# Sliding attention of a three-block kernel: squares, stick-breaking scaling and low parts on GpSimd, the last query tile ahead of the norm, repeated table loads left out

## The chip, the core and the metric

One core of a Trainium2 chip runs the whole program. The metric is the device time of one execution in microseconds (us), the median of three runs. The engines are TensorE (PE: matmuls and, beside them, weight loads), VectorE (DVE), ScalarE (ACT), GpSimd (POOL), and SyncE (SP), which issues the DMAs. Each engine works through its own instructions in order and waits on semaphores that others count up.

## What is computed

Three transformer blocks follow each other on 1024 tokens of width 1024. The change lies in the third, between its two attentions and the output projection. Cut to that:

```
def stick_breaking_attention(q, k, v):          # 8 heads of 64, causal
    z = q k^T * scale
    attn = exp(log_sigmoid(z) + suffix sums of log_sigmoid(-z))
    return attn v

def sliding_window_attention(q, k, v, sinks, rel_bias):   # 8 heads of 64, window 128
    logits = q k^T * scale + bias               # blocks of 128 queries x 256 keys
    m = max(max(logits), sink)
    p = exp(logits - m)
    denom = sum(p) + exp(sink - m)
    return (p / denom) v

def hybrid_mixer(h, ...):
    q_sb, k_sb, v_sb, q_sw, k_sw, v_sw = split(h @ w_in)
    sb_out = stick_breaking_attention(q_sb, k_sb, v_sb)
    swa_out = sliding_window_attention(q_sw, k_sw, v_sw, sinks, rel_bias)
    merged = concat([rms_norm(sb_out, sb_norm_g), rms_norm(swa_out, swa_norm_g)])
    return merged @ w_out                       # rms_norm: y * rsqrt(mean(y^2) + eps) * g
```

All of it is float32. A matmul of full precision is made of three of reduced precision: an operand is split into a high part (a rounded copy) and a low part (what is left), and high x high, high x low and low x high are summed. So every weight tile and every tile that enters a projection is split: ACT writes the high part, another engine subtracts it for the low part.

## The kernel before

Activations lie transposed: 128 features in the partitions, 1024 tokens along the row. Each engine has a class that writes its whole program by hand, in order; a wait is `q.wait_ge(*on(event))`, and an event is told by `.then_inc(*to(event))`.

The stick-breaking attention runs first. Its output, four tiles `y[0..3]` of 128x1024 (a pair of heads each), its squares summed in `n6_acc`. Then come 32 steps of sliding attention, four pairs of heads times eight blocks of 128 queries; step s is pair s // 8, block s % 8. In PE's `attention` a step is: `window_scores(s)` (four matmuls, L1292, into one of two pairs of PSUM banks), `window_turn(s - 2)` (transposes of the probabilities, L1302, one bank), `window_out(s - 3)` (products with the values, L1315). Between these three, a few matmuls of a background projection are placed (`run(rest, n)`, L1169): it makes the queries of the pairs to come (tiles `wq` 2 and 3, 48 matmuls each). A generator, `background`, holds them; a tile needs PSUM banks 2 and 3, which the consumer named in its job must have emptied.

The others follow the same steps. DVE: `window_max(s)` (bias and maximum, L3358, then two small instructions, L3362 and L3363, for the exponentials' bias and the sink's difference), `window_probabilities(s - 1)` (L3370, L3372, and L3375 twice: division by the sum). ACT: `window_exp(s)` (L2208, L2209), `window_turn(s - 2)` (the copy out of PSUM, L2218), `window_out(s - 3)` (every second step: eviction of 256 columns into `y[p + 4]`, L2225). Into these sequences other work is put at given steps:

- ACT step 11 and 22: `queries("wq", 2)` and `("wq", 3)` (L2122), which empty the background's banks, each followed by the high part of the next weight tile (L1338); DVE makes that tile's low part (L2418) at its steps 11 and 22.
- PE step 12: the mean of the stick-breaking squares (`means`), also into banks 2 and 3; ACT step 12: its `rsqrt`, a load of the table of functions (L1344), then Ln and Exp for both halves (L1347, L1350), into `y[7]`. The background's tile for pair 3 starts in the same PE step and waits for `act_n6_rstd`.
- DVE steps 23 to 26: scaling of `y[0..3]` by that rsqrt and the gain in one instruction (L2433); ACT steps 23 to 26: high part of each (L2181); DVE steps 24 to 27: low part (L2439).
- DVE from step 4 on: `window_squares`, on every second step a square and a sum of 256 columns (L3342, L3344; for the first pair the square alone, L3335), for the second norm.

After the steps, PE's `mix_out("3", ...)` begins the output projection with a pair of weight tiles (`project_pair`, L611). It takes the eight k tiles of its input in order: k = 0 and 1 (stick-breaking part, 24 matmuls), then the mean of the sliding squares (`window_mean`, L670), then k = 2 and 3, then k = 4 to 7 (sliding part, which ACT and DVE scale and split meanwhile in `window_norm`). The third matmul group of each k waits for its low part.

GpSimd has no work in this stretch; its program holds two runs of sums, one in the second block (L3677) and one at the end (L3683).

## Time and profile before

| | us |
|---|---|
| median of three runs | 3004.44 |
| lowest and highest | 3003.07, 3008.26 |
| the profiled execution | 3006.02 |
| its span, first to last instruction | 3004.5 |
| PE, DVE, ACT, POOL busy | 2873.4, 1931.1, 1311.4, 33.3 |
| granted clock of TensorE, mean | 0.986 of 2.4 GHz |

The profile is one execution. Its rows give the start of an instruction from the span's start, its duration, its engine, line and operation, what it writes and reads, and in brackets how long the engine was idle before it and which instruction released it. Matmuls are pipelined, so the shown durations of neighbours overlap; the distance between two starts says more.

### The profile page before, as it was taken

How to read it: one execution, taken by the hardware profiler on the slowest of the kernel's cores; microseconds unless marked ns; L12 is line 12 of the kernel's file. 1: busy time of each engine (PE TensorE's matmuls, PEld its weight loads, DVE VectorE, ACT ScalarE, POOL GpSimd, SP SyncE). 2: the span in 40 equal slices, each digit the busy share in tenths (PEclk: the TensorE clock that was granted, in tenths of full speed). 3: DMA queues.
4: the chain of work that ended last, by engine and by line, in shares of the span. 5: the costliest groups of instructions: out<-in, count | busy, mean ns of one | idle time of the engine just before them, and what ended most of it. 6: DMA issues, size and time to landing. Idle time of an engine off the chain costs nothing.

```text
span 3004.5 us, 35740 instructions
## 1 busy us (share of the span) xinstructions
PE 2873.4 (96%) x14310; PEld 2231.6 (74%) x14310; DVE 1931.1 (64%) x2887; ACT 1311.4 (44%) x2093; POOL 33.3 (1%) x29
## 2 busy tenths in 40 slices
PE   8999999999999997999999989999899999999998
PEld 7787787788888885777766767665566788888886
DVE  5443439776777777776784664667666755555576
ACT  4223425334443446454547454556543433323335
POOL 0000000000000002000000000000000000000001
PEclk9999999999999999999999999999989999999999
DMA  4211111111111111111010111000001111111112
GB/s 158 76 56 41 37 49 36 56 43 57 56 52 47 57 57 36 37 41 42 29 42 22 42 36 36 22 15 29 29 17 41 42 57 51 55 50 57 56 50 77
DMA packets 49986, 141.73 MB, mean 47 GB/s; under 512 B 12918, under 2 KB 16798, under 8 KB 49694
## 3 DMA queue, kind: packets, MB, share of 16 engines
q1 hardware_dynamic: 49822, 139.45, 14.8%
q8 instruction: 114, 1.87, 0.3%
q14 instruction: 50, 0.41, 0.0%
HBM read 135.16 MB, written 9.77 MB: 48 GB/s over the span
## 4 chain that ended last, share of the span: by engine, by line
PE 78%; DVE 11%; ACT 6%; issue 4%; POOL 0%; DMA 0%; SPq 0%; DVEq 0%; ACTq 0%; POOLq 0%
PE psum L907 24%; PE psum L578 16%; PE psum L983 13%; PE psum L1169 11%; PE psum L611 3%; PE psum L675 2%; PE psum L1251 1%; PE psum L1278 1%; PE psum L1106 1%; PE psum L1085 1%; PE psum L670 1%; PE psum L723 1%; DVE mlp_ta L2750 1%; DVE residual L2433 1%; ACT sb_left L2188 1%
## 5 line engine op out<-in xcount | busy, mean ns | idle before, releaser
L2338 ACT ACTIVATE w_hi<-w_raw 128x512 fp32r<-128x512 f32 x280 | 174.9, 625 | 320.6 <-DVE w_raw L3599 195.3
L2917 DVE TENSOR_TENSOR residual<-residual,psum 128x1024 f32<-128x1024 f32 x160 | 194.4, 1220 | 126.8 <-PE psum L983 126.8
L907 PE MATMUL psum<-h_hi,w_hi 128*128 128x512 f32 x640 | 249.1, 389 | 0.1
L907 PE MATMUL psum<-h_hi,w_lo 128*128 128x512 f32 x640 | 249.0, 389 | 0.0
L907 PE MATMUL psum<-h_lo,w_hi 128*128 128x512 f32 x640 | 248.9, 389 | 0.0
L578 PE MATMUL psum<-h_hi,w_hi 128*128 128x512 f32 x752 | 240.7, 401 | 6.9 <-DVE w_lo L2418 3.6
L578 PE MATMUL psum<-h_hi,w_lo 128*128 128x512 f32 x752 | 232.5, 390 | 0.0
L578 PE MATMUL psum<-h_lo,w_hi 128*128 128x512 f32 x752 | 232.1, 390 | 0.0
L3630 DVE TENSOR_TENSOR w_lo<-w_raw,w_hi 128x512 fp32r<-128x512 f32 x280 | 192.1, 686 | 36.4 <-ACT w_hi L2338 36.2
L2418 DVE TENSOR_TENSOR w_lo<-w_raw,w_hi 128x1024 fp32r<-128x1024 f32 x104 | 126.9, 1221 | 136.5 <-ACT w_hi L1338 136.1
L983 PE MATMUL psum<-mlp_act_hi,w_hi 128*128 128x512 f32 x640 | 199.1, 392 | 8.8 <-DVE residual L2917 6.8
L1169 PE MATMUL psum<-h_hi,w_lo 128*128 128x512 f32 x576 | 203.6, 413 | 0.0
L1169 PE MATMUL psum<-h_hi,w_hi 128*128 128x512 f32 x576 | 195.1, 418 | 5.0 <-ACT y L1350 2.4
L983 PE MATMUL psum<-mlp_act_hi,w_lo 128*128 128x512 f32 x640 | 197.9, 391 | 0.0
L983 PE MATMUL psum<-mlp_act_lo,w_hi 128*128 128x512 f32 x640 | 197.5, 390 | 0.0
L907 PE MATMUL psum<-mlp_t_hi,w_hi 128*128 128x512 f32 x480 | 188.4, 392 | 0.1
L907 PE MATMUL psum<-mlp_t_lo,w_hi 128*128 128x512 f32 x480 | 186.9, 389 | 0.0
L907 PE MATMUL psum<-mlp_t_hi,w_lo 128*128 128x512 f32 x480 | 186.8, 389 | 0.0
L1169 PE MATMUL psum<-h_lo,w_hi 128*128 128x512 f32 x576 | 185.0, 400 | 0.0
L578 PEld LDWEIGHTS psum<-h_hi,w_hi 128*128 128x128 f32 x752 | 139.7, 188 | 42.3 <-issue 11.3
L578 PEld LDWEIGHTS psum<-h_lo,w_hi 128*128 128x128 f32 x752 | 141.4, 188 | 30.0
L578 PEld LDWEIGHTS psum<-h_hi,w_lo 128*128 128x128 f32 x752 | 141.4, 188 | 30.0
(452 smaller groups left out, 5573.6 us busy)
## 6 DMA issues: line engine op xcount, KB each, us to landing
w_raw<-in_weights SPq DMA_DIRECT2D x228, 512.0 KB, 3.6
residual<-in_x_t SPq DMA_DIRECT2D x8, 512.0 KB, 9.7
out_t<-residual SPq DMA_DIRECT2D x16, 256.0 KB, 2.0
rel_copies<-rel_rows SPq DMA_DIRECT2D x8, 480.0 KB, 6.0
na_bias<-rel_copies SPq DMA_DIRECT2D x8, 240.0 KB, 4.4
band_copies<-band_rows SPq DMA_DIRECT2D x8, 192.0 KB, 6.2
ret_rotary<-in_rotary SPq DMA_DIRECT2D x1, 1024.0 KB, 12.6
swa_bias<-band_copies SPq DMA_DIRECT2D x4, 256.0 KB, 2.9
```

The lines of the kernel that those rows point to most:

```text
L578: ins = self.pe.matmul(out[:, s], w[:, k, at:at + P], src(k, low)[:, s], start=(k == 0 and part == 0), stop=(k == n_k - 1 and part == 2))
L611: ins = pe.matmul(out[j][:, s], w[:, k, :], self.h(k, low)[:, s], start=(n == 0 and part == 0), stop=(n == KD - 1 and part == 2))
L670: self.pe.matmul(out[:, s], self.m.c(ones), src[:, s], start=True, stop=True).then_inc(*self.to(*told, half))
L675: ins = self.pe.transpose(out[:, b * P:(b + 1) * P], src[:, at:at + P], self.m.c("ident"))
L723: ins = pe.matmul(out[:, s], w[:, k, :], self.h(k, low)[:, s], start=(k == 0 and part == 0), stop=(k == KD - 1 and part == 2))
L907: ins = self.pe.matmul(out[bank[j]], w[:, k, :], x(k), start=(j in emptied and k == 0 and part == 0), stop=(k == 3 and part == 2), skip_gr ...
L983: ins = self.pe.matmul(out[:, s], w, x[:, k, s], start=(k == 0 and part == 0), stop=(k == 1 and part == 2))
L1169: ins = self.pe.matmul(out[:, s], w[:, k, :], self.h(k, low)[:, s], start=(k == 0 and part == 0), stop=(k == KD - 1 and part == 2))
L2338: ins = self.act.activation(dst, src, ACT.Copy)
L2418: self.dve.tensor_tensor(self.m.w_lo[:, n % 2, :], self.m.raw[:, n % 2, :], self.m.w_hi[:, n % 2, :].bitcast(F32), ALU.subtract).then_inc( ...
L2917: self.dve.tensor_tensor(x, x, self.m.place["down", t, n], ALU.add).then_inc(*self.to("dve_down", t, n))
L3630: ins = self.dve.tensor_tensor(lo, src, hi.bitcast(F32), ALU.subtract)
```

## The change

On ACT the table load ahead of the two rsqrts is left out (`loaded=True`); the first goes to a buffer of its own, `n6_rstd`, from ACT's step 12 to 19. PE places eight background matmuls in a step instead of six, begins with step 2 instead of 3, starts the last query tile at step 10, and makes the mean of the stick-breaking squares at step 18, after that tile. ACT empties the query tiles at steps 9 and 17 and takes the high parts of `y[0..3]` at steps 22, 25, 28 and 31; DVE splits the weight tiles at steps 10 and 18.

GpSimd gets a program of its own for the 32 steps, `window`: the squares and sums of the sliding output, all but the last pair, which stays on DVE; the scaling of `y[0..3]`, now in two instructions, by the rsqrt and by the gain; and the low parts of `y[0..3]`. A new wait stands ahead of `window_mean` on PE (GpSimd's sums of the last pair) and ahead of the second rsqrt on ACT (GpSimd's low parts).

```diff
 class TensorProgram:                       # mix_out, attention, window_mean
+        first_half = "pool_y_lo3" if block == "3" else "dve_y_lo" + block
...
-        TURN, OUT, VTOK, MEAN = 2, 3, 5, 12
+        TURN, OUT, VTOK, MEAN, WQ3 = 2, 3, 5, 18, 10
...
                 self.means(out, "mean512", m.n6_acc, "pe_n6_mean")
+            elif step == WQ3:
                 rest = self.background([(sb_tile("wq", 3), 2, ("act_wq", 3))])
-            elif step >= 3 and step != MEAN + 1:
-                self.run(rest, 3)
+            self.run(rest, 4)
             if TURN <= step < PAIRS * NCH + TURN:
                 self.window_turn(step - TURN)
-            if step >= 3 and step not in (MEAN, MEAN + 1):
-                self.run(rest, 3)
+            self.run(rest, 4)
...
     def window_mean(self):
+        for n in range(1, NCH - 2, 2):
+            self.q.wait_ge(*self.on("pool_wtotal", PAIRS - 1, n))
 class ScalarProgram:                       # attention, window_norm
-            if step == 11:
+            if step == 9:
                 q.wait_ge(*on("pe_wscore", 0, NCH - 1))
                 self.queries("wq", 2)
                 self.split_up_to(B3 + 18)
-            elif step == MEAN:
-                self.rsqrt(m.place[("pe_n6_mean",)], m.y[:, 7, :], EPS, ("pe_n6_mean",), ("act_n6_rstd",))
-            elif step == 22:
+            elif step == 17:
                 q.wait_ge(*on("pe_wscore", 1, NCH - 1))
                 self.queries("wq", 3)
                 self.split_up_to(B3 + 19)
-            elif 23 <= step < 27:
-                k = step - 23
-                q.wait_ge(*on("dve_n6_scaled", k))
+            elif step == 19:
+                self.rsqrt(m.place[("pe_n6_mean",)], m.n6_rstd, EPS, ("pe_n6_mean",), ("act_n6_rstd",), loaded=True)
+            elif step in N6_HIGH:
+                k = N6_HIGH.index(step)
+                q.wait_ge(*on("pool_n6_scaled", k))
                 act.activation(m.h_hi[:, k, :], m.y[:, k, :], ACT.Copy).then_inc(*self.to("act_y_hi3", k))
...
     def window_norm(self):
-        self.rsqrt(m.place[("pe_n7_mean",)], m.y[:, 0, :], EPS, ("pe_n7_mean",), ("act_n7_rstd",))
+        for k in range(4):
+            q.wait_ge(*on("pool_y_lo3", k))
+        self.rsqrt(m.place[("pe_n7_mean",)], m.y[:, 0, :], EPS, ("pe_n7_mean",), ("act_n7_rstd",), loaded=True)
 class VectorProgram:                       # attention
-            if step >= OUT:
-                self.window_squares(step - OUT)
+            if step == PAIRS * NCH + OUT - 1:
+                self.last_squares()
...
-            elif step == 11:
+            elif step == 10:
                 self.split_up_to(B3 + 18)
-            elif step == 22:
+            elif step == 18:
                 self.split_up_to(B3 + 19)
-            if 23 <= step < 27:
-                ...                        # scaling of y[k], L3279
-            if 24 <= step < 28:
-                ...                        # low part of y[k], L3282
+N6_HIGH = (22, 25, 28, 31)
 class PoolProgram:
+    def window_squares(self, p, n):
+        m, q, s = self.m, self.q, slice((n - 1) * CH, (n + 1) * CH)
+        y, square = m.y[:, p + 4, s], m.square[:, 0:BAND]
+        q.wait_ge(*self.on("act_wout", p, n))
+        if p == 0:
+            self.pool.tensor_tensor(m.total[:, s], y, y, ALU.mult).then_inc(*self.to("pool_wtotal", p, n))
+            return
+        ...                                # waits for the sum before it
+        self.pool.tensor_tensor(square, y, y, ALU.mult).then_inc(*self.to("pool_wsquare", p, n))
+        q.wait_ge(*self.on("pool_wsquare", p, n))
+        self.pool.tensor_tensor(m.total[:, s], m.total[:, s], square, ALU.add).then_inc(*self.to("pool_wtotal", p, n))
+    def window(self):
+        ...
+        for step in range(PAIRS * NCH):
+            p, n = divmod(step, NCH)
+            if n % 2 and step < PAIRS * NCH - 1:
+                self.window_squares(p, n)
+            if step + 4 in N6_HIGH:
+                k = N6_HIGH.index(step + 4)
+                y = m.y[:, k, :]
+                q.wait_ge(*on("act_n6_rstd", 1))
+                self.pool.tensor_tensor(y, y, m.n6_rstd[:], ALU.mult).then_inc(*to("pool_n6_normed", k))
+                q.wait_ge(*on("pool_n6_normed", k))
+                self.pool.tensor_scalar(y, y, m.v("sb_norm_g_3", k), None, ALU.mult).then_inc(*to("pool_n6_scaled", k))
+            if step + 3 in N6_HIGH:
+                self.low(N6_HIGH.index(step + 3))
+    def low(self, k):
+        self.q.wait_ge(*self.on("act_y_hi3", k))
+        self.pool.tensor_tensor(m.h_lo[:, k, :], m.y[:, k, :], m.h_hi[:, k, :].bitcast(F32), ALU.subtract).then_inc(
+            *self.to("pool_y_lo3", k))
```

## Rows read from the trace of the kernel before

**Rows 1.** The page, part 1: busy time, share of the span and instructions of each engine.
```profile
PE 2873.4 (96%) x14310; PEld 2231.6 (74%) x14310; DVE 1931.1 (64%) x2887; ACT 1311.4 (44%) x2093; POOL 33.3 (1%) x29
```
**Rows 2.** Stretches: busy PE, PEld, DVE, ACT, POOL (instructions), clock, DMA share, GB/s.
```profile
2130.00:2140.00 10.00, 5.49 (x36) 3.04 (x36) 6.88 (x32) 7.53 (x15) 0.00 (x0) 1.00 0.00 0
...
2180.00:2190.00 10.00, 6.99 (x34) 4.18 (x34) 9.76 (x30) 5.92 (x17) 0.00 (x0) 0.50 0.00 0
2190.00:2200.00 10.00, 7.74 (x40) 4.39 (x40) 9.34 (x39) 6.15 (x20) 0.00 (x0) 0.50 0.01 2
```
**Rows 3.** Timeline of PE: start, duration, engine, line, operation, [idle before <- releaser].
```profile
2098.44 0.70 PE L1292 MATMUL psum<-swa_k,sb_q 64*128 64x256 f32 x4
...
2107.56 0.70 PE L1292 MATMUL psum<-swa_k,sb_q 64*128 64x256 f32 x4
...
2110.79 0.70 PE L1292 MATMUL psum<-swa_k,sb_q 64*128 64x256 f32 x4
...
2140.42 1.19 PE L1169 MATMUL psum<-h_hi,w_hi 128*128 128x512 f32 x2 [2.38 <-ACT y L1350]
...
2166.55 0.70 PE L1292 MATMUL psum<-swa_k,sb_q 64*128 64x256 f32 x4
...
2168.35 0.70 PE L1292 MATMUL psum<-swa_k,sb_q 64*128 64x256 f32 x4
...
2176.38 1.11 PE L1302 MATMUL psum<-common,swa_p 128*128 128x128 f32 x4 [4.40 <-ACT swa_pt L2218]
...
2209.30 0.73 PE L611 MATMUL psum<-h_hi,w_hi 128*128 128x512 f32 x2
```
**Rows 4.** Timeline of DVE, the maxima of steps 12 and 13.
```profile
2133.26 0.48 DVE L3358 CUSTOM_DVE_ANT_0 swa_p<-psum,swa_bias,swa_sinks 128x256 f32<-128x256 f32 x1
...
2135.26 0.47 DVE L3358 CUSTOM_DVE_ANT_0 swa_p<-psum,swa_bias,swa_sinks 128x256 f32<-128x256 f32 x1
```
**Rows 5.** Timeline of ACT, the query tile, both table loads and a high part.
```profile
2128.55 0.51 ACT L2208 ACTIVATE swa_p<-swa_p,swa_stat 128x256 f32<-128x256 f32 x1 [1.30 <-DVE swa_stat L3363]
...
2130.12 1.01 ACT L2122 ACTIVATE sb_q<-psum 128x1024 f32<-128x1024 f32 x1
...
2136.40 1.28 ACT L1344 ACT_TABLE_LOAD   x1
...
2177.57 1.06 ACT L2181 ACTIVATE h_hi<-y 128x1024 fp32r<-128x1024 f32 x1 [1.25 <-DVE y L2433]
...
2215.94 0.69 ACT L1347 ACTIVATE y<-psum,common 128x512 f32<-128x512 f32 x1 [4.84 <-PE psum L670]
```
**Rows 6.** Groups of DVE in 2091 to 2210 | busy us, mean ns | idle before.
```profile
L3375 DVE TENSOR_SCALAR swa_p<-swa_p,swa_stat 128x256 f32<-128x256 f32 x56 | 17.2, 350 | 1.0
...
L2433 DVE SCALAR_TENSOR_TENSOR y<-y,vectors 128x1024 f32<-128x1024 f32 x4 | 5.1, 1277 | 0.0
L3342 DVE TENSOR_TENSOR attn_square<-y 128x256 f32<-128x256 f32 x12 | 5.0, 418 | 2.0 <-ACT y L2225 2.0
...
L2439 DVE TENSOR_TENSOR h_lo<-y,h_hi 128x1024 fp32r<-128x1024 f32 x4 | 4.9, 1217 | 0.0
```
**Rows 7.** Groups of POOL in the whole span, columns as in rows 6.
```profile
L3683 POOL TENSOR_TENSOR l_sq<-l_sq,l_sq 128x512 f32<-128x512 f32 x10 | 12.9, 1291 | 1827.0 <-ACT l_sq L2370 1826.6
```
**Rows 8.** Timeline of DVE and POOL in the second block's sums, in order of time.
```profile
1132.93 1.18 DVE L2874 TENSOR_TENSOR norm_acc<-norm_acc,norm_buf 128x512 f32<-128x512 f32 x1
...
1133.81 1.45 POOL L3677 TENSOR_TENSOR norm_acc<-norm_acc,norm_buf 128x512 f32<-128x512 f32 x1 [0.25 <-ACT norm_buf L1741]
...
1134.63 1.18 DVE L2874 TENSOR_TENSOR norm_acc<-norm_acc,norm_buf 128x512 f32<-128x512 f32 x1
```
**Rows 9.** DVE's instructions on one tile, norm_acc: min/median/max ns, first and last start.
```profile
L2874 DVE TENSOR_TENSOR norm_acc<-norm_acc,norm_buf x14: 1153/1179/1374, 1127.7 to 1151.1; 128x512 f32<-128x512 f32 x14
...
L2680 DVE TENSOR_TENSOR norm_acc<-norm_acc,norm_buf x2: 684/684/685, 444.5 to 451.1; 128x512 f32<-128x512 f32 x2
...
L3151 DVE TENSOR_SCALAR norm_acc<-residual,vectors x1: 753/753/753, 1678.3 to 1678.3; 128x1024 f32<-128x1024 f32 x1
```

More of the change, by code:

```diff
@@ L799, in mix_out @@
         self.n_acc = 0
-        self.project_pair(lambda k: ("act_y_hi" + block, k), lambda k: ("dve_y_lo" + block, k), (add, 0), (add, 1),
-                          between, parts)
+        first_half = "pool_y_lo3" if block == "3" else "dve_y_lo" + block
+        self.project_pair(lambda k: ("act_y_hi" + block, k), lambda k: (first_half if k < 4 else "dve_y_lo" + block, k),
+                          (add, 0), (add, 1), between, parts)
         for n in range(2, KD):
@@ L2125, in attention @@
     def attention(self):
-        TURN, OUT, MEAN = 2, 3, 12
+        TURN, OUT = 2, 3
         act, q, m, on = self.act, self.q, self.m, self.on
@@ L3376, in window_probabilities, with last_squares @@
         ins.then_inc(*to("dve_wprob", p, n))
-    def window_squares(self, step):
-        p, n = divmod(step, NCH)
-        if n % 2 == 0:
-            return
+    def last_squares(self):
+        p, n = PAIRS - 1, NCH - 1
         m, s = self.m, slice((n - 1) * CH, (n + 1) * CH)
         self.q.wait_ge(*self.on("act_wout", p, n))
-        self.add_square(m.total[:, s], m.y[:, p + 4, s], p == 0, ("dve_wsquare", p, n), ("dve_wtotal", p, n),
-                        ("dve_wtotal", p - 1, n))
+        self.q.wait_ge(*self.on("pool_wtotal", p, n - 2))
+        self.add_square(m.total[:, s], m.y[:, p + 4, s], False, ("dve_wsquare", p, n), ("dve_wtotal", p, n),
+                        ("pool_wtotal", p - 1, n))
     def window_norm(self):
@@ L3669, in __init__ @@
         self.q, self.pool, self.m, self.on, self.to = Queue(nc.gpsimd), nc.gpsimd, mem, s.on, s.to
+    def window_squares(self, p, n):
[5 more added lines that the diff above has]
+            return
+        if (p, n) == (1, 1):
+            q.wait_ge(*self.on("dve_sacc", PAIRS - 1, STICK_DONE[-1]))
+        else:
+            q.wait_ge(*(self.on("pool_wtotal", p, n - 2) if n > 1 else self.on("pool_wtotal", p - 1, NCH - 1)))
+        self.pool.tensor_tensor(square, y, y, ALU.mult).then_inc(*self.to("pool_wsquare", p, n))
+        q.wait_ge(*self.on("pool_wsquare", p, n))
+        self.pool.tensor_tensor(m.total[:, s], m.total[:, s], square, ALU.add).then_inc(*self.to("pool_wtotal", p, n))
+    def window(self):
+        m, q, on, to = self.m, self.q, self.on, self.to
+        q.wait_ge(*on("pe_sz", PAIRS - 1, len(STICK) - 1))
+        q.wait_ge(*on("dve_sprob", PAIRS - 1, len(STICK) - 1))
+        for step in range(PAIRS * NCH):
[12 more added lines that the diff above has]
+    def low(self, k):
+        m = self.m
+        self.q.wait_ge(*self.on("act_y_hi3", k))
+        self.pool.tensor_tensor(m.h_lo[:, k, :], m.y[:, k, :], m.h_hi[:, k, :].bitcast(F32), ALU.subtract).then_inc(
+            *self.to("pool_y_lo3", k))
     def program(self):
@@ L3677, in program @@
                 self.pool.tensor_tensor(total, total, self.m.n3_square(k, half), ALU.add).then_inc(*self.to("pool_n3_acc", k, half))
+        self.window()
         for half in range(2):
```

9 lines of the change are left out of this document (1 added, 8 removed).

## Prediction, made before the result was known

> **What bounds the kernel now.** I read the page first: TensorE (PE) is busy 96% of the span [rows 1], so an edit counts only where PE waits. The edits lie between the first score matmuls of the sliding attention and the first matmul of the output projection (L611, 2209.30) [rows 3]. The table by stretches shows where PE waits there: 5.49 of 10 us busy in 2130 to 2140, 6.99 and 7.74 in 2180 to 2200, and there the clock is 0.50, the lower level, 1.2 GHz [rows 2]. The timeline of PE gives the pace. A step with six background matmuls takes 3.23 (2107.56 to 2110.79), one without 1.80 (2166.55 to 2168.35), so one costs 0.24 and a step with eight takes 3.70 [rows 3]. VectorE (DVE) has 2.00 of its own work in a step, from one L3358 to the next with nothing between them [rows 4], so with background work PE sets the pace, and without it the chain scores, maximum (DVE), exponentials (ACT), scaling (DVE), transposes (PE), copy (ACT). ACT works strictly in order; what it waits for holds the next step's exponentials. After L611 PE has no gap until 2250, since its 72 first matmuls cover the second norm; I expect no change there.
>
> **The change up to step 22.** Both kernels issue the same PE work between the scores of step 2 (2098.44) and those of step 22 (2166.55): 96 background matmuls in 12 steps of eight instead of 16 of six, and one mean. Only waits differ. Before they are about 8.9: 68.1 less 59.2 of work (20 steps at 1.80 less 1.4 for narrow or partial ones, 96 x 0.24, some 1.8 for the mean); the one in the rows is 2.38, behind the rsqrt, before 2140.42 [rows 3]. After I count 7.4: 1.5 at step 10 and 1.3 at step 18, where PE needs the banks that ACT empties (L2122, 1.01, behind exponentials and a copy that take 1.57, 2128.55 to 2130.12) [rows 5]; 2.4 and 0.9 behind the rsqrt at step 19, whose table load (1.28, L1344) is gone but whose four passes, from its end at 2137.68 to the 2140.42 of PE, stay [rows 3, 5]; 1.3 in small ones. Scores of step 22 so come **1.3 to 1.5 earlier**, at 2165.2; I take 1.3. The second dropped load is worth nothing: ACT idles 4.84 behind it, waiting for the mean [rows 5]. The split of the next two weight tiles moves up with the queries on ACT and DVE, and frees the load buffer earlier, so SP's 512 KB loads start earlier; the DMA engines are all but idle in the stretches shown (0.00 to 0.01) [rows 2], so I cost them at nothing; a load that met another would be hidden by the two tiles in hand. The query tile's bank wait of 4.40 before 2176.38 [rows 3] falls away later on; that is in the comparison below, which takes the old stretch whole.
>
> **What leaves DVE.** 12 squares at 0.42, as many sums and four first squares of the same width (less one pair that stays), four scalings at 1.28 and four low parts at 1.22 [rows 6]: about 21 us, of which the scalings and low parts lay in steps 23 to 28, where DVE was busy 9.76 of 10 us [rows 2].
>
> **What GpSimd (POOL) pays.** The trace shows one form of it, 128x512 with two inputs: 1.29 alone [rows 7]. The form of the sums beside it on DVE takes 0.684 alone (L2680) and 1.15 to 1.37 in all 14 cases while POOL works (L2874) [rows 9]. The pairs say why: POOL's 1133.81 + 1.45 ends at 1135.26, DVE's 1134.63 + 1.18 at 1135.81, so DVE's read starts when POOL's ends; and POOL's end is 1.15 behind the end of the DVE instruction before it (1132.93 + 1.18 = 1134.11) [rows 8]. **One works at a time**, in both directions. Of POOL's 1.30, then, 1.15 is reading and 0.15 is not: 2.25 ns a column. Estimates from that: 0.73 for 256 columns, 2.45 for 1024 (in proportion 0.65 and 2.6). The multiplication by the gain (128x1024, one tensor) isn't shown on POOL. It lies between DVE's 0.75 for the same form (L3151) [rows 9] and 2.45; I take 1.3, about half the two-input price for half the inputs. So a square and its sum cost 1.55, a scaling 3.8 (3.2 to 4.9), a low part 2.45.
>
> The Trainium skill, page "GPSIMD Engine Reference", section "Engine selection", advises against this kind of move: elementwise work with two inputs is about 2x slower there than on VectorE, and one-input work runs at about line rate. The rows agree for two inputs (1.29 against 0.684); by the page the gain pass would be nearer 0.9, and the sum below about 1 us lower.
>
> Which DVE instructions of a step wait? L3363 and L3370 read two SBUF tensors like L2874. L3375 reads one, but its form takes 0.75 for 1024 columns (L3151) where two inputs take 1.22 (L2439), 0.35 and 0.42 at 256 (L3375, L3342) [rows 6, 9]: per us it draws about as much from SBUF as those with two inputs, so I put it with L2874, the nearest row. L3358 reads one tensor in SBUF and one in PSUM and waits for nothing, as L2881 does beside POOL.
>
> The Trainium skill, page "SBUF — State Buffer", section "SBUF: two separate sides", states the exclusion for instructions with two SBUF inputs and for those in a 2-port mode, held for the whole instruction. By that L3375 waits and the first case below holds; no run here shows that half of it.
>
> **From step 22 to the projection.** POOL's queue is square, scaling, low part by step, and each square waits for an eviction on ACT three steps on. So the scaling for the high part of step 25 stands behind a square that ACT releases only in step 24, and that of step 31 behind one of step 30; ACT waits for it in front of the next exponentials. At the lower clock:
> - Scores 22 to the end of the first high part: 6.3 (transposes and products at 1.1 each, as at 2176.38 [rows 3], exponentials and copy 1.6, eviction 0.4, high part 1.06 (L2181) [rows 5]).
> - First round, to the second high part: the low part holds L3363 and L3375 of steps 23 and 24, so ACT's eviction comes 6.7 later; then square 1.55, scaling 3.8, 0.45 of turns for DVE, high part 1.06: 13.6.
> - Second: low part plus rest of a step 2.8, exponentials to eviction 2.0, POOL 5.8, and 0.9 in which ACT's own step 28 is late, high part 1.06: 12.6.
> - Third: as the first, with the square of step 25 ahead of the low part: 7.0 + 5.6 + 1.06 = 13.6.
> - Last transposes, copies and products to L611: 3.7.
>
> The sum is 49.8, against 42.75 before (2166.55 to 2209.30); less the 1.3, **5.7 later**. At the higher clock (2.4 GHz) PE's 1.1s become 0.66 and the sum falls to about 1.2 later. Before, an idle of 4.40 was followed by 0.50 in 2180 to 2200 [rows 2, 3]; after has two such idles, behind the scalings for steps 25 and 31, and no background matmuls. If it is still low at L611, the first matmuls cost 1.5 more, as the ones after 2140.42 did (1.19 for two against 0.73 at 2209.30) [rows 3]. I take **+5.0**. GpSimd's squares of steps 1 to 17 I cost at nothing: 0.73 holds DVE at most twice in two steps of 3.70, in which DVE works 2.0 each; in the light steps 8, 9 and 16 to 18 that cover is thin, 0.5 each.
>
> **Added waits.** PE's mean now waits for POOL's last square: low part and square end 4.2 behind the last high part, the mean is issued 3.7 + 5.4 behind it; 72 matmuls queue there, with 4.9 in hand. ACT's second rsqrt waits for the low parts (2.5), also covered. POOL has nothing else queued until 2974.
>
> **The rivals.**
> 1. *Only two-tensor instructions wait for POOL*; L3375 doesn't. The rounds become 11.6, 9.7 and 10.4, the end 3.2, and L611 comes at about 2205 at the higher clock, 2209 at the lower: take 2 earlier, 3002.4. For: [rows 9] show two inputs alone. Against: L3375's rate.
> 2. *POOL runs beside DVE at no loss, or at half the price*: ACT then hardly waits, steps of 2.3 to 3.15 over nine steps: 6 to 9 earlier, 2997. It decides if a scaling costs under 2.5. Against: all 14 rows of L2874.
> 3. *POOL sets the pace entirely*: the gain pass costs 2.45 and every DVE instruction loses its turn to POOL again. Three rounds at 1.15 more, the turns 1.5, the slow start of the projection 1.5 : 11 later, 3015. It decides where ACT waits at all three of steps 25, 28 and 31.
> 4. *The early part doesn't do what I count*: each of the two emptied banks costs 2.4, the size of the idle before 2140.42, instead of 1.5 and 1.3: 2 later, 3011.4. That lies within the range of the others, so it has no chance of its own.
>
> **How the numbers follow.** The profiled execution took 3006.0 (span 3004.5), 1.6 above the median of the three runs, 3004.44; +5.0 makes 3011.0 of it, 3009.4 of the median. Chances: forecast 0.42, first rival 0.24, second 0.19, third 0.15. 0.2% is 6.0 us, about what a measurement of this kernel can tell from no change. The forecast's own range (3005.6 to 3011.6) has a third above 3010.4; with the third rival, slower is 0.31. Same: the rest of the forecast, the first rival, some of the second: 0.49. Faster: most of the second and an edge of the first: 0.20. Leaving out a tenth on each side: 2997 to 3015.
>
> **What would show it.** Right: ACT's L2181 waits 4 to 5 us on POOL at steps 25 and 31; DVE's L3363, L3370 and L3375 end behind POOL's ends, with times over 1 us; clock 0.50 from about 2165 to L611; POOL's 1024-wide passes near 2.45. Wrong: L3375 stays at 0.35 beside POOL (first rival); no wait at L2181 (second); PE waits at the mean of the total (a wait that I called covered); a clock of 1.00 throughout.

## The result, and the profile after

The changed kernel takes 3012.83 us (median of 11 runs, 3009.76 to 3014.54). The kernel before took 3007.43 in the same comparison. The ratio is 1.0020, with a 95% interval of 1.0012 to 1.0029: **6.0 us slower, between 3.6 and 8.7**. One run of the kernel before took 7310.65; the ratio goes by the others. The prediction was 5.0 slower. The time came out as forecast; the working behind it did not hold in several steps, and their errors had opposite signs, so the agreement is in part luck. The experiments below show which steps.

The profiled execution took 3014.54 us (span 3013.2), 1.7 above its median. In the lines below, names of lines have moved with the change: the maxima L3358 are now L3353, L3362, L3363, L3370 and L3375 are now L3357, L3358, L3365 and L3370, ACT's high parts L2181 are now L2184, and the projection L611 is now L612.

Part 1 of the page of the changed kernel (busy time, share of the span and instructions of each engine):

```profile
PE 2876.8 (95%) x14310; PEld 2235.9 (74%) x14310; DVE 1931.4 (64%) x2853; ACT 1308.5 (43%) x2091; POOL 80.7 (3%) x67
```

GpSimd took over 47 us of work (80.7 against 33.3) [rows 1], and 34 instructions left VectorE, yet VectorE is as busy as before: 1931.4 against 1931.1 us. That is one half of the case: on VectorE, what left was replaced by waiting, which the profile counts as busy. The other half is ACT, which waits for GpSimd.

The timeline of PE of the changed kernel: the scores of steps 2, 22 and 31, the longest wait, and the first matmul of the projection (start, duration, engine, line, operation, idle before).

```profile
2099.67 0.70 PE L1293 MATMUL psum<-swa_k,sb_q 64*128 64x256 f32 x4
...
2168.13 0.70 PE L1293 MATMUL psum<-swa_k,sb_q 64*128 64x256 f32 x4
...
2202.82 0.70 PE L1293 MATMUL psum<-swa_k,sb_q 64*128 64x256 f32 x4
...
2213.01 1.12 PE L1303 MATMUL psum<-common,swa_p 128*128 128x128 f32 x4 [4.61 <-ACT swa_pt L2221]
...
2215.96 1.21 PE L612 MATMUL psum<-h_hi,w_hi 128*128 128x512 f32 x2
```

Against [rows 3], step 2 to step 22 takes 68.46 us instead of 68.11, and step 22 to the projection 47.83 instead of 42.75. The second stretch splits at the scores of step 31, which stood at 2202.35 before. Two tables of stretches show it (busy time of PE, PEld, DVE, ACT, POOL with instructions, then the clock and the DMA share), first of the kernel before, then of the changed one:

```profile
2166.55:2202.35 35.80, 24.64 (x140) 14.47 (x139) 30.10 (x115) 20.40 (x60) 0.00 (x0) 0.62 0.05 16
2202.35:2209.30 6.95, 5.03 (x51) 3.23 (x49) 5.16 (x22) 5.10 (x16) 0.00 (x0) 1.00 0.00 0
```

```profile
2168.13:2202.82 34.69, 24.33 (x141) 14.49 (x139) 29.91 (x97) 17.60 (x59) 28.58 (x18) 0.66 0.00 1
2202.82:2215.96 13.14, 6.81 (x50) 4.57 (x49) 6.99 (x18) 5.84 (x17) 9.88 (x7) 0.65 0.00 0
```

From the scores of step 22 to those of step 31 the change even gains 1.1 us; behind them it loses 6.2 (13.14 against 6.95). VectorE is busy 36.9 us in the two stretches together, against 35.3, though it has no scaling, no low part and only the last square left. What it does instead is in its groups, of the stretch 2166 to 2210 of the kernel before and of 2168 to 2216 of the changed one (busy us, mean ns of one, idle before):

```profile
L3370 DVE TENSOR_TENSOR swa_stat<-swa_stat 128x2 f32<-128x2 f32 x11 | 1.7, 154 | 0.0
L3362 DVE TENSOR_SCALAR swa_stat<-swa_stat 128x2 f32<-128x2 f32 x10 | 1.7, 169 | 0.3
L3363 DVE TENSOR_TENSOR swa_stat<-swa_sinks,swa_stat 128x2 f32<-128x2 f32 x10 | 1.5, 153 | 0.0
```

```profile
L3370 DVE TENSOR_SCALAR swa_p<-swa_p,swa_stat 128x256 f32<-128x256 f32 x20 | 11.2, 600 | 0.3
L3353 DVE CUSTOM_DVE_ANT_0 swa_p<-psum,swa_bias,swa_sinks 128x256 f32<-128x256 f32 x18 | 7.9, 478 | 4.2 <-issue 4.2
L3365 DVE TENSOR_TENSOR swa_stat<-swa_stat 128x2 f32<-128x2 f32 x11 | 6.9, 630 | 0.0
L3357 DVE TENSOR_SCALAR swa_stat<-swa_stat 128x2 f32<-128x2 f32 x10 | 6.3, 634 | 0.3
L3358 DVE TENSOR_TENSOR swa_stat<-swa_sinks,swa_stat 128x2 f32<-128x2 f32 x10 | 4.3, 434 | 0.0
```

Instructions on two numbers per partition, 0.15 to 0.17 us before, now take 0.43 to 0.63 on average; the scaling of the probabilities takes 0.60 instead of 0.35 [rows 6]. Only the maxima, which read PSUM, stay at 0.478. Summed over the four lines (0.25 x 20, 0.48 x 11, 0.46 x 10, 0.28 x 10) that is about 18 us of instructions held up, some of them at the same time, against some 16 us of squares, scalings and low parts that left.

The holder is seen by laying GpSimd's timeline beside VectorE's. GpSimd in the changed kernel, a pass of the first round and then the last round; three rows of VectorE; ACT's four high parts:

```profile
2181.04 2.34 POOL L3697 TENSOR_TENSOR y<-y,n_rstd 128x1024 f32<-128x1024 f32 x1
...
2204.66 0.63 POOL L3680 TENSOR_TENSOR attn_square<-y 128x256 f32<-128x256 f32 x1 [4.00 <-ACT y L2228]
2205.36 0.72 POOL L3682 TENSOR_TENSOR swa_total<-swa_total,attn_square 128x256 f32<-128x256 f32 x1
2206.04 2.40 POOL L3697 TENSOR_TENSOR y<-y,n_rstd 128x1024 f32<-128x1024 f32 x1
2208.54 2.84 POOL L3699 TENSOR_SCALAR y<-y,vectors 128x1024 f32<-128x1024 f32 x1
2212.55 2.35 POOL L3706 TENSOR_TENSOR h_lo<-y,h_hi 128x1024 fp32r<-128x1024 f32 x1 [1.17 <-ACT h_hi L2184]
```

```profile
2181.09 2.32 DVE L3358 TENSOR_TENSOR swa_stat<-swa_sinks,swa_stat 128x2 f32<-128x2 f32 x1
...
2195.18 0.61 DVE L3370 TENSOR_SCALAR swa_p<-swa_p,swa_stat 128x256 f32<-128x256 f32 x2
...
2206.16 2.30 DVE L3365 TENSOR_TENSOR swa_stat<-swa_stat 128x2 f32<-128x2 f32 x1
```

```profile
2174.03 1.06 ACT L2184 ACTIVATE h_hi<-y 128x1024 fp32r<-128x1024 f32 x1 [0.92 <-POOL y L3699]
...
2186.36 1.06 ACT L2184 ACTIVATE h_hi<-y 128x1024 fp32r<-128x1024 f32 x1 [1.26 <-POOL y L3699]
...
2196.74 1.05 ACT L2184 ACTIVATE h_hi<-y 128x1024 fp32r<-128x1024 f32 x1
...
2211.42 1.06 ACT L2184 ACTIVATE h_hi<-y 128x1024 fp32r<-128x1024 f32 x1 [4.98 <-POOL y L3699]
```

VectorE's addition of two numbers, issued at 2206.16, ends at 2208.46, with the end of GpSimd's 1024-column pass (2206.04 + 2.40 = 2208.44); its instruction of 2181.09 ends in the same way at 2183.41, 0.03 behind the pass of 2181.04. ACT's fourth high part starts 0.04 behind the end of the gain pass (2208.54 + 2.84 = 2211.38), after 4.98 us in which ACT did nothing, though a block of transposes had been waiting to be copied since 2207.4. GpSimd had idled 4.00 us ahead of that, for a square that ACT releases late. So there are two costs: **VectorE held, and ACT standing in its queue for GpSimd**.

### The profile page after: what moved, and what is told of

Read it like the earlier page. It is cut to its first block, busy times and chain, and to the rows that moved or that the text cites. A ratio compares the mean times of both kernels' runs of the same rounds, so it can differ in the third digit from the quotient of the medians.

```text
span 3013.2 us, 35745 instructions
## 1 busy us (share of the span) xinstructions
PE 2876.8 (95%) x14310; PEld 2235.9 (74%) x14310; DVE 1931.4 (64%) x2853; ACT 1308.5 (43%) x2091; POOL 80.7 (3%) x67
## 3 DMA queue, kind: packets, MB, share of 16 engines
q8 instruction: 114, 1.87, 0.3%
## 4 chain that ended last, share of the span: by engine, by line
PE 78%; DVE 10%; ACT 6%; issue 4%; POOL 0%; DMA 0%; DVEq 0%; ACTq 0%; SPq 0%; POOLq 0%
PE psum L909 23%; PE psum L579 16%; PE psum L985 13%; PE psum L1171 10%; PE psum L612 3%; PE psum L676 2%; PE psum L1252 1%; PE psum L1279 1%; PE psum L1108 1%; PE psum L652 1%; PE psum L1087 1%; PE psum L671 1%; PE psum L724 1%; DVE mlp_ta L2755 1%; DVE residual L2438 1%
```

## The experiments

All times are medians, beside runs of the kernel before in the same comparison (3007 for the changed kernel, 3005 to 3006 for the others). "Path" is the time from the scores of step 2 to the first matmul of the projection in the profiled execution: 110.86 us before, 116.29 after. The interval of a ratio is about 0.0009 to either side, so two ratios that differ by less than some 0.0013 (4 us) are not told apart.

| kernel | median us | ratio to before | interval | path us |
|---|---|---|---|---|
| changed kernel | 3012.83 | 1.0020 | 1.0012 to 1.0029 | 116.29 |
| order_only | 3003.36 | 0.9992 | 0.9983 to 1.0001 | 109.41 |
| squares_dve | 3008.54 | 1.0015 | 1.0006 to 1.0024 | 115.04 |
| scale_dve | 2998.06 | 0.9976 | 0.9967 to 0.9985 | 107.19 |
| spaced_dve | 3000.78 | 0.9986 | 0.9977 to 0.9995 | 106.26 |
| no_gain | 3009.20 | 1.0014 | 1.0006 to 1.0023 | 115.43 |
| no_act_wait | 3008.59 | 1.0001 | 0.9992 to 1.0010 | 112.17 |
| scale_first | 3010.22 | 1.0013 | 1.0004 to 1.0022 | 115.22 |
| loads_back | 3012.55 | 1.0022 | 1.0013 to 1.0031 | 115.53 |
| warm | 3012.10 | 1.0024 | 1.0014 to 1.0034 | 116.43 |
| spread_early | 2998.42 | 0.9973 | 0.9962 to 0.9984 | 104.43 |

**order_only**: the new order without GpSimd.

```diff
-N6_HIGH = (22, 25, 28, 31)
+N6_HIGH = (23, 24, 25, 26)
-        self.window()
-            if step == PAIRS * NCH + OUT - 1:
-                self.last_squares()
+            if step >= OUT:
+                self.window_squares(step - OUT)
+            if step in N6_HIGH:
+                self.scale(y, y, m.v("sb_norm_g_3", k), m.n6_rstd[:], ("dve_n6_scaled", k))
+            if step - 1 in N6_HIGH:
+                self.low(k, m.y[:, k, :], m.h_hi[:, k, :], "act_y_hi3", "dve_y_lo3")
```

> The changed kernel with everything that it gave to GpSimd back on VectorE, at the places of the kernel before (squares behind their evictions, scalings in steps 23 to 26 as one instruction each, low parts one step later). What stays of the change: eight background matmuls a step, the mean at step 18, the query tiles at steps 9 and 17, the rsqrt into a buffer of its own, and no repeated table loads. Theory A (the loss lies in what GpSimd does): the stretch up to the scores of step 22 takes about what it takes in the changed kernel (68.5 us from the scores of step 2, 0.35 more than before), and from there to the first matmul of the projection it takes 35 to 38 us, since the query tile's wait of 4.40 is gone and the scalings start on VectorE at once: 4 to 7 us faster than before, 3000 to 3003. Theory B (the loss lies in the new order: the background matmuls are used up by step 15, PE idles behind that and its clock falls): no faster than before, up to as slow as the changed kernel, 3007 to 3013.

It is 2.4 us faster than before by the ratio, with an interval that just takes in no change. Theory B falls: the order isn't what made the change slow. But the 4 to 7 us of theory A aren't there either. From step 22 the path is 41.93, not 35 to 38. The three steps from 22 to 24 do win: 8.09 instead of 11.93, since the wait of 4.40 [rows 3] is gone. What follows gives 3.0 of that back (33.84 instead of 30.82): four scalings and four low parts that follow each other step by step still make steps 25 to 29 of 3.65 to 5.49 us, where the kernel before has 3.64 to 4.98. Why they take longer than before wasn't tested.

**squares_dve, scale_dve, spaced_dve**: which part of GpSimd's work it is.

The lines are those of the diff above, apart: squares_dve has the ones with the squares, scale_dve the ones with `self.scale` and `self.low`, spaced_dve both; the steps stay (22, 25, 28, 31).

> The changed kernel with the squares and their sums back on VectorE, the scalings and low parts still on GpSimd. Theory A (GpSimd's 1.4 us of squares ahead of a scaling, and the eviction that each square waits for, delay ACT's high parts): two of the three rounds between high parts become 1.4 to 2 shorter, VectorE has 0.84 more in every second step, mostly while GpSimd holds it up anyway: 2 to 4 us faster than the changed kernel. Rival C (only the scalings count, the squares fit into GpSimd's idle time): no change, or 1 us slower from VectorE's 0.84 a pair of steps.

> The changed kernel with the scalings (one instruction of 1.28 us each) and low parts back on VectorE, in steps 22, 25, 28 and 31 and one step behind; GpSimd keeps the squares. Theory A: GpSimd's squares cost VectorE at most 1.3 us in every second step; no engine waits for a scaling of 5.3 us any more; ten steps of 2.8 to 3.4 us and an end of 5 make 33 to 39 us from the scores of step 22 to the projection instead of 47.8: 9 to 14 us faster than the changed kernel, 2999 to 3004, and close to the run that has only the new order. Theory B (new order and clock): 47 us again, no gain over the changed kernel.

> The run with the scalings back on VectorE in steps 22, 25, 28 and 31 (2998.1, 7 us faster than before), now with the squares on VectorE too, so that GpSimd has no part in the stretch; against the run with the new order alone (3003.4) only the place of the scalings and low parts differs: one in three steps instead of one in every step. Theory A (VectorE is the bound of steps 23 to 28 when four scalings stand there, and a square costs it about as much held by GpSimd as done itself): spreading is worth 2 to 5 us, 2998 to 3001, and within 1.5 us of the run with the squares on GpSimd. Rival H (what that run gained came from the squares that left VectorE): no faster than the order alone, 3003.

With the three and the changed kernel, squares and scalings each stand on either engine, at the same steps. Moving the scalings and low parts to GpSimd costs 0.0044 of the time with the squares on GpSimd (0.9976 to 1.0020, 13 us) and 0.0029 with them on VectorE (0.9986 to 1.0015, 9 us); the intervals don't touch. Moving the squares changes 0.0005 in one case and -0.0010 in the other; both lie within the intervals, so what squares are worth isn't settled. squares_dve was expected 2 to 4 us faster than the changed kernel; it is 1.5 by the ratios and 4.3 by the medians, beside kernels before that differ by 2.4, so it isn't told apart from no change. spaced_dve against order_only differs only in the steps of the scalings: 0.0006, again inside the intervals, though the path is 3.2 shorter. Theory A was right that scale_dve would be the best of these, and rival H isn't refuted by the times.

scale_dve is **faster than both kernels**: 7.2 us below the kernel before. Its VectorE in the steps from 22 on (same columns as the groups above; in this kernel's numbering L3378 is the scaling of the probabilities, L3365 and L3373 are two of the small instructions), and behind it GpSimd in the changed kernel:

```profile
L3378 DVE TENSOR_SCALAR swa_p<-swa_p,swa_stat 128x256 f32<-128x256 f32 x20 | 6.8, 384 | 0.3
L2437 DVE SCALAR_TENSOR_TENSOR y<-y,vectors,n_rstd 128x1024 f32<-128x1024 f32 x4 | 5.1, 1275 | 0.0
L2443 DVE TENSOR_TENSOR h_lo<-y,h_hi 128x1024 fp32r<-128x1024 f32 x4 | 4.9, 1218 | 0.2 <-ACT h_hi L2183 0.2
L3365 DVE TENSOR_SCALAR swa_stat<-swa_stat 128x2 f32<-128x2 f32 x10 | 2.3, 233 | 0.3
L3373 DVE TENSOR_TENSOR swa_stat<-swa_stat 128x2 f32<-128x2 f32 x11 | 2.1, 190 | 0.0
```

```profile
L3699 POOL TENSOR_SCALAR y<-y,vectors 128x1024 f32<-128x1024 f32 x4 | 11.5, 2885 | 0.4
L3697 POOL TENSOR_TENSOR y<-y,n_rstd 128x1024 f32<-128x1024 f32 x4 | 9.5, 2372 | 0.0
L3706 POOL TENSOR_TENSOR h_lo<-y,h_hi 128x1024 fp32r<-128x1024 f32 x4 | 9.5, 2366 | 2.3 <-ACT h_hi L2184 2.3
L3682 POOL TENSOR_TENSOR swa_total<-swa_total,attn_square 128x256 f32<-128x256 f32 x11 | 8.0, 727 | 0.9
L3680 POOL TENSOR_TENSOR attn_square<-y 128x256 f32<-128x256 f32 x11 | 6.8, 623 | 35.2 <-ACT y L2228 35.2
```

The eight passes of scalings and low parts cost VectorE 10.0 us when it does them itself. On GpSimd the same work is twelve passes and took 30.5, and the instructions of VectorE that take 0.19 to 0.38 in scale_dve took 0.60 to 0.63 beside it.

**no_act_wait and no_gain**: how the cost is made up.

```diff
 no_act_wait:
-                q.wait_ge(*on("pool_n6_scaled", k))
-                act.activation(m.h_hi[:, k, :], m.y[:, k, :], ACT.Copy)
+                act.activation(m.h_hi[:, k, :], m.n6_rstd[:], ACT.Copy)
 no_gain:
-                q.wait_ge(*on("pool_n6_normed", k))
-                self.pool.tensor_scalar(y, y, m.v("sb_norm_g_3", k), None, ALU.mult)
```

> The changed kernel, with ACT's four high parts copied from the buffer of the rsqrt instead of the scaled tile, so that ACT has nothing to wait for; GpSimd does its scalings and low parts as before, a low part waits for its scaling. The high parts are thus not those of the reference. In the changed kernel ACT waited 0.92, 1.26, 0 and 4.98 us for GpSimd in front of the four. Theory F (the cost is VectorE held by GpSimd's two-tensor passes; ACT's waits are only where it shows): at most 2.5 us faster than the changed kernel. Theory G (the cost is ACT, in order, standing in front of the next exponentials for a scaling of 5.3 us): 5 to 7 us faster, at the kernel before or up to 1.5 us below it.

> The changed kernel without GpSimd's pass over the gain (2.88 us for 128x1024), so that the multiplication by the gain is left out; all else stays. Theory A (GpSimd's queue sets the high parts): the first and third high part gain about 1 us (they waited 0.9 and 0), the second and fourth up to 2.9 each: 5 to 8 us faster than the changed kernel, about where the kernel before is. Rival D (only GpSimd's two-tensor passes matter, since they hold VectorE; the gain pass runs beside it): less than 3 us faster. Theory B: no change.

Without ACT's waits the kernel is 5.7 us faster than the changed one (1.0001 against 1.0020), as theory G said; its runs spread more than the others (3001.71 to 3010.95), so the size is rough. What remains between it and scale_dve, 0.0025 or 7.5 us, can't be ACT's waits, which neither has for GpSimd. Both have the squares on GpSimd; they differ in who does the scalings and low parts. So about half of the 13 us goes with ACT's waits, and theory F, which gave them 2.5 at most, falls. That the other half is VectorE held is argued from the groups above; no run takes away the holds alone.

Without the gain pass, 2.89 us of work each time, only 1.8 us of the time is won by the ratios (3.6 by the medians), and the intervals overlap: less than theory A's 5 to 8, and rival D's number. In the profiled execution the three rounds between high parts take 33.62 together instead of 37.39, 3.8 less where 8.7 of work left GpSimd. The rows of no_gain show where it went back, in the last round (GpSimd, ACT, VectorE):

```profile
2208.69 2.35 POOL L3704 TENSOR_TENSOR h_lo<-y,h_hi 128x1024 fp32r<-128x1024 f32 x1 [1.17 <-ACT h_hi L2184]
```

```profile
2207.56 1.06 ACT L2184 ACTIVATE h_hi<-y 128x1024 fp32r<-128x1024 f32 x1 [0.54 <-POOL y L3697]
```

```profile
2208.70 2.76 DVE L3370 TENSOR_SCALAR swa_p<-swa_p,swa_stat 128x256 f32<-128x256 f32 x2
```

ACT's high part comes 3.3 us earlier than in the changed kernel, counted from the scores of step 2, and waits 0.54 instead of 4.98. But then the low part starts at 2208.69, in the same moment as the last step's probabilities, and holds these 2.1 us beyond their 0.62. In the changed kernel they had been done during the gain pass.

**scale_first**: the order on GpSimd, as the prediction's second step had it.

```diff
-            if n % 2 and step < PAIRS * NCH - 1:
-                self.window_squares(p, n)
             if step + 4 in N6_HIGH:
...
+            if n % 2 and step < PAIRS * NCH - 1:
+                self.window_squares(p, n)
```

> The changed kernel with one order turned round on GpSimd: where a step has both, the scaling is issued ahead of the square (steps 21 and 27, for the second and the fourth high part). Nothing is added or left out. In the changed kernel GpSimd idled 4.00 us ahead of the square of step 27, which ACT releases only in step 30, and ACT then waited 4.98 us for the scaling behind it. Theory A (the prediction's step: the square ahead, with its eviction, delays the scaling that ACT waits for): the fourth scaling starts 4 to 5 us earlier, ACT's wait in step 31 is 0 to 1 us, and the kernel is 3 to 6 us faster than the changed one, 3007 to 3010. Theory F (VectorE held by GpSimd sets the end in any case): less than 1.5 us faster, since the scaling then holds VectorE in steps 29 and 30.

ACT's waits in steps 25 and 31 are gone, as expected. The time is 2.1 us lower by the ratios, 2.6 by the medians: between the two theories, and the intervals overlap, so it isn't told apart from no change. The last round of this kernel (ACT, then VectorE) shows why so little is won:

```profile
2205.05 0.51 ACT L2211 ACTIVATE swa_p<-swa_p,swa_stat 128x256 f32<-128x256 f32 x1 [4.35 <-DVE swa_stat L3358]
...
2210.19 1.04 ACT L2184 ACTIVATE h_hi<-y 128x1024 fp32r<-128x1024 f32 x1
```

```profile
2198.92 2.31 DVE L3365 TENSOR_TENSOR swa_stat<-swa_stat 128x2 f32<-128x2 f32 x1
...
2201.46 2.47 DVE L3370 TENSOR_SCALAR swa_p<-swa_p,swa_stat 128x256 f32<-128x256 f32 x2
```

The low part and the scaling now follow each other without the square's wait between them, and hold VectorE twice in one step; ACT waits 4.35 for the maximum of step 30 instead of 4.98 for the scaling. The wait moved from one queue to the other.

**loads_back, warm**: two terms of the sum by themselves.

```diff
 loads_back:
-                self.rsqrt(m.place[("pe_n6_mean",)], m.n6_rstd, EPS, ("pe_n6_mean",), ("act_n6_rstd",), loaded=True)
+                self.rsqrt(m.place[("pe_n6_mean",)], m.n6_rstd, EPS, ("pe_n6_mean",), ("act_n6_rstd",))
-        self.rsqrt(m.place[("pe_n7_mean",)], m.y[:, 0, :], EPS, ("pe_n7_mean",), ("act_n7_rstd",), loaded=True)
+        self.rsqrt(m.place[("pe_n7_mean",)], m.y[:, 0, :], EPS, ("pe_n7_mean",), ("act_n7_rstd",))
 warm:
+            if step >= 22:
+                self.q.wait_ge(*self.on("act_n6_rstd", 1))
+                self.pe.matmul(m.place["pe_n6_mean",][:, 0:HALF], m.c("ident"), m.n6_rstd[:, 0:HALF], start=True, stop=True)
```

> The changed kernel with the two table loads of ACT back (1.28 us each in the trace of the kernel before). Theory: the first stands at step 19, where ACT in the changed kernel had no idle time ahead of the rsqrt, and is on the path: 1.3 us slower than the changed kernel. The second stands ahead of the wait for the mean of the total, where ACT idled 6.70 us: nothing. Rival: neither costs anything, since the scores of step 22 are followed by waits that take it up.

> The changed kernel with one more matmul of 512 columns (identity times the rsqrt's buffer, into banks that nobody reads) on TensorE in each of the steps 22 to 34, between scores and transposes, to see what the low clock from 2170 to 2220 (granted 0.50 to 0.84) costs. One such matmul of four passes takes about 1 us at full clock by the mean's (1.95 for two). Theory A (GpSimd's queue sets the pace, TensorE waits 1 to 5 us a step): no faster than the changed kernel, up to 4 us slower if the clock stays low. Rival E (the low clock is what was lost: transposes and products of 1.1 us each instead of 0.66): granted clock above 0.9 and 3 to 6 us faster.

The table loads change nothing that can be measured (1.0022 against 1.0020); the times can't tell the 1.3 of the theory from nothing. In the trace of loads_back the scores of step 22 come 2.0 later, so the first load is on the path there, and the stretch behind them is 2.8 shorter: what was lost comes back in waits that follow, as the rival had it, 2.1 of it in the third round.

In warm, the clock is back (same columns as the tables of stretches; 0.63 and 0.67 in the changed kernel):

```profile
2170.00:2180.00 10.00, 8.62 (x57) 4.54 (x56) 9.62 (x36) 6.27 (x21) 7.90 (x6) 1.00 0.01 2
2180.00:2190.00 10.00, 6.03 (x40) 2.90 (x40) 7.79 (x25) 4.79 (x17) 8.65 (x5) 1.00 0.00 1
```

```profile
2186.88 1.06 ACT L2187 ACTIVATE h_hi<-y 128x1024 fp32r<-128x1024 f32 x1 [5.02 <-POOL y L3702]
...
2209.67 1.06 ACT L2187 ACTIVATE h_hi<-y 128x1024 fp32r<-128x1024 f32 x1 [5.08 <-POOL y L3702]
```

The time isn't: 3012.10, the path 116.43. The second and third high parts start 86.89 and 97.09 behind the scores of step 2, against 86.69 and 97.07 in the changed kernel: up to there the quicker TensorE wins nothing, ACT only waits longer for GpSimd. The fourth comes earlier, by 2.1, and the end behind it takes that back: the clock falls again in the wait of 5.08, and one of the added matmuls stands there with 2.08 us.

That the 2.1 come from the clock isn't shown. The trace of loads_back, which has no added matmuls, shows the same long wait in step 25 and the same rounds between high parts as warm, 12.38, 10.20 and 12.59 against 12.51, 10.20 and 12.59 (the changed kernel: 12.33, 10.37 and 14.69), at a lower clock (ACT, then a stretch):

```profile
2186.54 1.06 ACT L2184 ACTIVATE h_hi<-y 128x1024 fp32r<-128x1024 f32 x1 [4.22 <-POOL y L3699]
...
2209.33 1.06 ACT L2184 ACTIVATE h_hi<-y 128x1024 fp32r<-128x1024 f32 x1 [5.09 <-POOL y L3699]
```

```profile
2190.00:2200.00 10.00, 7.51 (x47) 4.31 (x46) 9.27 (x32) 5.31 (x18) 9.75 (x8) 0.76 0.01 2
```

What sets the wait of step 25 is who comes first. In the changed kernel VectorE's L3358 is issued at 2181.09, 0.05 behind GpSimd's scaling, and is held 2.32; in loads_back it is through at 2180.62, ahead of the scaling at 2181.18, and ACT arrives early and waits 4.22 itself. The round is as long either way. So warm gives no sign of the 3 to 6 us of rival E. It sets no bound on the clock either, since the added matmuls take TensorE's time themselves (1.12 for one, 2.08 at the end).

**spread_early**: scale_dve with its four scalings one step earlier (N6_HIGH = 21, 24, 27, 30).

> The run with the scalings on VectorE and the squares on GpSimd (2998.1), with the four scalings one step earlier: high parts in steps 21, 24, 27 and 30. There the stretch from the scores of step 31 to the projection took 9.6 us, of which the last scaling, high part and low part stood ahead of the last step's chain. Theory: that end becomes 1.5 to 3 us shorter, and the rest is as it was: 2995 to 2997. Rival: VectorE waits in step 21 for the rsqrt (which ended 2 us ahead of VectorE's step 22 there) and gives the gain back: no change.

In the time there is no difference to scale_dve (0.9973 against 0.9976). The path is 2.8 shorter, but 1.8 of that lies ahead of step 22, where scale_dve's execution had a slow start at step 10. The end from the scores of step 31 takes 8.9 instead of 9.6: 0.7 won, less than the 1.5 to 3 expected, so the last scaling was not most of what held the end up. VectorE is not idle ahead of its scaling in step 21, so the rival's wait for the rsqrt wasn't there.

**probe**: GpSimd's passes by themselves.

```diff
+        r, half, g = m.n6_rstd, slice(0, HALF), m.v("sb_norm_g_3", 0)
+        self.pool.tensor_scalar(r[:, half], r[:, half], g, None, ALU.mult)
+        self.pool.tensor_scalar(r[:], r[:], g, None, ALU.mult)
+        self.pool.tensor_scalar(r[:], r[:], 0.5, None, ALU.mult)
+        self.pool.tensor_tensor(r[:], r[:], r[:], ALU.add)
```

> The changed kernel with four more instructions on GpSimd behind its last square, on a buffer that is no longer read, while VectorE idles (in the changed kernel 2217.4 to 2224.6): a multiplication by a per-partition column of 128x512, the same of 128x1024, one by a constant of 128x1024, and a two-tensor addition of 128x1024. Theory (the gain pass is slow by itself): 2.8 to 2.9 us for 1024 columns beside an idle VectorE, half of that for 512; the two-tensor addition 2.4. Rival (the gain pass took 2.88 because VectorE held it up): 1.2 to 1.5 us for 1024 columns. If the constant is much cheaper than the column, it is the column that costs.

The timeline of GpSimd; VectorE idled from 2217.4 to 2224.3:

```profile
2216.00 1.56 POOL L3704 TENSOR_SCALAR n_rstd<-n_rstd,vectors 128x512 f32<-128x512 f32 x1
2217.66 2.85 POOL L3706 TENSOR_SCALAR n_rstd<-n_rstd,vectors 128x1024 f32<-128x1024 f32 x1
2220.60 2.77 POOL L3708 TENSOR_SCALAR n_rstd<-n_rstd 128x1024 f32<-128x1024 f32 x1
2223.45 1.90 POOL L3710 TENSOR_TENSOR n_rstd<-n_rstd 128x1024 f32<-128x1024 f32 x1
```

The gain pass is slow by itself: 2.85 beside an idle VectorE, and a constant (2.77) is hardly cheaper than a column. Up to the projection this program is the changed kernel's, and its execution repeats what was read above: a path of 116.29, and ACT's waits of 0.93, 1.25, none and 4.99 in front of the four high parts.

## Why the prediction was right, and where it was not

- **The time.** +5.0 forecast, +6.0 (3.6 to 8.7) measured, 5.4 on the path in the profiled execution. Behind the scores of step 22 the sum said 49.8 and the trace shows 47.83; ahead of them it said 1.3 earlier and the trace shows 0.35 later. The two misses, 1.65 too early and 1.97 too late, nearly cancel: that part of the agreement is luck.
- **Up to step 22**: wrong by 1.65. The prediction counted 7.4 us of waits; the changed kernel has 9.54 (1.83 at step 10 for 1.5, 1.87 at step 18 for 1.3, 1.54 ahead of the rsqrt's passes and 2.16 behind them for 3.3, and four small ones, 2.14 in sum, for 1.3). Part is GpSimd's squares in the light steps, which the prediction named (0.5 each) and costed at nothing: steps 10 and 18 take 5.37 and 5.27, in order_only without them 4.94 and 4.80. That stretch gained only 0.63 in order_only too. The old wait of 4.40 was not for a bank: its row names ACT's copy (L2218) as what ended it.
- **Which instructions of VectorE wait**: right, with the rows that the prediction asked for. The one-input scaling of the probabilities (now L3370) is held like the two-tensor ones, so the first rival falls; L3357, on two numbers, is held as well, which the prediction had left out, without harm since it stands just ahead of L3358. The Trainium skill, page "SBUF — State Buffer", section "SBUF: two separate sides", fits the two-tensor passes: the holds of 2.30 to 2.32 end with them. It doesn't fit the gain pass, which lets VectorE through in its middle (last section).
- **GpSimd's prices**: the squares (0.62 and 0.73), the scaling by the rstd (2.37) and the low part (2.37) as forecast (0.73, 0.73, 2.45, 2.45). The **gain pass** is the term that was mis-sized: 2.89, where the prediction took 1.3 and bounded it by 2.45 above. Taking a one-input pass to be at most as long as a two-input one of its width was the error. The Trainium skill, page "GPSIMD Engine Reference", section "Engine selection", which puts one-input work at about line rate, pointed further off (the prediction's estimate by it is 0.9); the 2.85 of probe decides.
- **How a round adds up**: the sum strings GpSimd's passes, VectorE's turns and ACT's passes one behind the other. With the gain pass at its real price it would have been 3 x 1.58 longer, 54.5 for the 47.83 that were measured, so other terms were too long by 6.7. no_gain shows one reason: 8.7 of work less on GpSimd shortens the rounds by 3.8, since VectorE is then held at another place.
- **The clock** is another candidate. The prediction put 4.5 us (5.7 against 1.2) on TensorE's lower level, 1.2 GHz. The granted clock was low for much of the stretch, 0.66 and 0.65, though not 0.50 throughout. At the higher clock and with the gain pass at its real price the prediction's own sum gives 1.2 + 3 x 1.58 = 5.9, near what was measured; that isn't a proof. warm, at 1.00 in most of the stretch, is no faster, and its first two rounds come as in the changed kernel; what the clock alone cost behind the third high part stays open.
- **The rounds**: 13.6, 12.6, 13.6 and an end of 3.7 behind a first part of 6.3 were forecast; measured 12.33, 10.37, 14.69, 3.48 and 6.96. The forecast of a wait of 4 to 5 us in step 31 held (4.98), that for step 25 didn't (1.26): there VectorE was held first (2.32 at 2181.09), and ACT came late itself; in loads_back and warm, where VectorE came first, it is 4.22 and 5.02. None stood in front of step 28, as forecast. Where the square ahead of the scaling decides, in step 31, scale_first shows the step: without it the wait goes, and VectorE, held, gives most of it back: the three rounds together take 35.79 instead of 37.39.
- **Rivals.** Two, GpSimd beside VectorE at no loss, falls with 0.43 to 0.63 for instructions of 0.15. Three, GpSimd setting the pace entirely, asked for a wait in all three of steps 25, 28 and 31 and 11 us; there were two, and 6 us. Its price for the gain pass (2.45) was nearer than the forecast's. The chance of slower doesn't add up: a third of 0.42 and 0.15 make 0.29, not 0.31.
- **Added waits and loads**: as forecast. The mean of the total comes 6.07 behind the projection's first matmul, 5.58 before, without an idle of PE; the 0.5 is the slow start of the projection (1.21 against 0.73 for its first matmuls), for which the prediction had 1.5. Nothing that the times can tell is lost or won by the table loads.

## What to carry to other kernels

Work that is moved to an engine whose passes hold up the one relieved must be costed on both: what the mover pays, and what the relieved engine loses while the other works. Here ten microseconds of VectorE's work became thirty of GpSimd's, and VectorE stayed as busy as before. Short, seldom passes (the squares) did no harm that could be measured; long ones in front of an in-order queue did. The kernels that keep the long passes on VectorE, one in three steps, were the fastest (scale_dve, spread_early, spaced_dve); what the spreading alone is worth wasn't settled. And when a sum comes out right, test its largest terms by themselves: here one pass was priced at less than half, three times over, and the total didn't show it.

## What the runs showed of the hardware

- On GpSimd a multiplication by a column or a constant (2.85 and 2.77 for 128x1024) is slower than a two-tensor pass of the same width (2.37; one whose inputs are the same tensor took 1.90).
- The gain pass holds VectorE only in part. In the changed kernel, VectorE's pair at 2195.18 ran in its usual 0.61 inside GpSimd's pass of 2193.68 to 2196.69, while pairs issued at the start of such a pass took 1.23 and 1.36. How the pass divides wasn't tested further.
- The clock can fall in one execution and not in another of the same program. Up to step 10 the changed kernel, no_gain and scale_first are the same, and in all three PE waits 1.83 to 1.86 there. From those scores to the next it takes 5.37 at a granted clock of 1.00 (2.4 GHz) in the changed kernel, but 6.80 at 0.77 in no_gain and 6.92 at 0.75 in scale_first, where it lay at the lower level for a part. So the paths of single profiles carry about 1.5 us that come from no edit; those of no_gain, scale_first and scale_dve (6.87) do.
